# Gating scale and shift on GpSimd moved behind the wait for the second block's probabilities

## The diff under test

GpSimd's wait for `pn_done` of the second block (block 1) stood between the scale and shift of the gating values and the lows of piece 8. Now it stands ahead of the scale and shift, which so run directly ahead of the lows of pieces 8 and 9. No operation is added or removed.

```diff
                 pool.wait_ge(gvar_set, l + 1)
                 pool.tensor_tensor(rstd, ve, mhalf, ALU.pow).then_inc(grstd_set, 1)
 
+                pool.wait_ge(pn_done, TT * l + 2)
                 pool.wait_ge(gvh_set, l + 1)
                 pool.wait_ge(row_in, 16 * (l + 1))
                 for i, op in ((0, ALU.mult), (1, ALU.add)):
                     link(pool.tensor_tensor(gv, gv, rowm[:, GM * i:GM * i + GM].unsqueeze(1).broadcast_to([P, TT, GM]), op))
                 pool.sem_inc(gvn_set, 1)
-                pool.wait_ge(pn_done, TT * l + 2)
                 piece_lows(l, 8)
                 piece_lows(l, 9)
```

## The program it belongs to

```python
h = x @ w_in + b_in
c = silu(layer_norm(causal_depthwise_conv(a * sigmoid(g), conv_w, conv_b), ...))   # 256 channels
att = sliding_window_sink_attention(q, k, v, sinks)                                # 8 heads of 64
gm = spatial_gating(gelu(h[..., OFF_GMLP:]), gmlp_ln_g, gmlp_ln_b, w_s, b_s)       # 256 channels
out = concatenate([c, att, gm]) @ w_out + b_out

def spatial_gating(z, ln_g, ln_b, w_s, b_s):
    u = z[..., :GMLP_WIDTH]
    v = layer_norm(z[..., GMLP_WIDTH:], ln_g, ln_b)      # (v - mean) * rstd * ln_g + ln_b
    sv = einsum('hij,bsjhc->bsihc', masked_w, v_blocks) + b_s
    return u * sv
```

## Where the time went without the edit

| what | value |
|---|---|
| median of 3 runs | 943.93 us (942.88 to 945.69) |
| the profiled execution | 938.3 us, span 936.5 us |
| PE busy | 867.4 us (93%) |
| DVE (VectorE) busy | 403.8 us (43%) |
| POOL (GpSimd) busy | 300.3 us (32%) |
| ACT (ScalarE) busy | 253.6 us (27%) |
| chain that ended last, by engine | PE 65%, DVE 20%, DMA 10%, issue 2%, ACT 2%, POOL 0% |

### Profiler output for the unedited kernel

The page is one execution under the profiler, slowest core; times in us unless marked ns, Lnnn a source line. Parts: engine busy times, 40 slices in busy tenths (PEclk is TensorE's granted clock), DMA queues, the critical chain, the costliest instruction groups (busy, mean ns, idle before and its releaser), DMA issues.

```text
span 936.5 us, 15865 instructions
## 1 busy us (share of the span) xinstructions
PE 867.4 (93%) x5987; PEld 570.8 (61%) x5987; DVE 403.8 (43%) x924; ACT 253.6 (27%) x473; POOL 300.3 (32%) x223
## 2 busy tenths in 40 slices
PE   6999799889999998999999997998899999979995
PEld 5877578755555554555488776787555555545551
DVE  5997746732111111111559977467321111111126
ACT  5324842301111111111233248423012111111111
POOL 0632446222222221221534324462222222212233
PEclk9999899979999999999999998999799999999998
DMA  9761067799999999996814210677999999999955
GB/s 322 279 226 56 11 266 308 283 416 405 404 407 401 408 406 406 403 396 196 178 38 135 91 55 9 265 311 293 416 399 346 400 406 405 408 408 399 401 146 163
DMA packets 66278, 273.33 MB, mean 292 GB/s; under 512 B 8722, under 2 KB 24242, under 8 KB 41136
## 3 DMA queue, kind: packets, MB, share of 16 engines
q1 hardware_dynamic: 53792, 247.14, 66.1%
q0 software_dynamic: 12432, 25.41, 11.2%
HBM read 256.83 MB, written 22.02 MB: 298 GB/s over the span
## 4 chain that ended last, share of the span: by engine, by line
PE 65%; DVE 20%; DMA 10%; issue 2%; ACT 2%; POOL 0%; DVEq 0%; SPq 0%; ACTq 0%; POOLq 0%
PE bank L790 28%; PE bank L445 15%; PE bank L796 14%; DMA w_down<-in_exp_w_down 8%; DVE bank L1168 8%; PE bank L773 2%; DVE xTl L1137 2%; DMA moemem<-x_rows,first_tok 2%; DVE w_gate L1144 1%; PE bank L780 1%; PE bank L840 1%; PE bank L783 1%; DVE w_gate L1145 1%; DVE w_down L1143 1%; DVE xtok L1299 1%
## 5 line engine op out<-in xcount | busy, mean ns | idle before, releaser
L1414 DVE TENSOR_TENSOR moemem<-bank,moemem 64x128 f32<-64x128 f32 x172 | 48.3, 281 | 309.1 <-ACT moemem L1046 306.4
L1634 POOL DMA_INDIRECT moemem<-x_rows,gather_idx x43 | 44.9, 1045 | 284.5 <-DVE moemem L1428 260.4
L790 PE MATMUL bank<-w_up,moemem 128*64 128x256 f32 x1088 | 126.5, 386 | 2.2 <-DMA w_up<-in_exp_w_wide 2.2
L1581 POOL TENSOR_TENSOR wl<-w_gate,wh 128x2048 fp32r<-128x2048 f32 x17 | 78.0, 4590 | 126.4 <-ACT wh L909 98.4
L445 PE MATMUL bank<-xTh,wh 128*128 128x512 f32 (+1 forms) x256 | 101.1, 395 | 11.2 <-DVE xTl L1137 9.9
L790 PEld LDWEIGHTS bank<-w_up,moemem 128*64 128x64 f32 x1088 | 79.6, 140 | 47.1 <-issue 10.6
L1046 ACT ACTIVATE moemem<-bank 64x256 f32<-64x256 f32 x86 | 32.7, 381 | 246.3 <-PE bank L790 246.3
L445 PE MATMUL bank<-xTl,wh 128*128 128x512 f32 (+1 forms) x256 | 95.4, 373 | 0.0
L445 PE MATMUL bank<-xTh,wl 128*128 128x512 f32 (+1 forms) x256 | 95.2, 372 | 0.0
L1628 POOL DMA_INDIRECT y_rows<-moemem,scatter_idx x44 | 71.0, 1614 | 62.3 <-ACT moemem L1051 54.5
L790 PE MATMUL bank<-w_gate,moemem 128*64 128x256 f32 x736 | 83.4, 379 | 3.7 <-DMA w_gate<-in_exp_w_wide 3.7
(11 more groups left out here) (227 smaller groups left out, 1278.9 us busy)
## 6 DMA issues: line engine op xcount, KB each, us to landing
w_up<-in_exp_w_wide SPq DMA_DIRECT2D x24, 2048.0 KB
w_gate<-in_exp_w_wide SPq DMA_DIRECT2D x16, 2048.0 KB, 20.6
w_down<-in_exp_w_down SPq DMA_DIRECT2D x16, 2048.0 KB, 25.1
w_down<-in_exp_w_wide SPq DMA_DIRECT2D x8, 2048.0 KB
w_gate<-in_exp_w_down SPq DMA_DIRECT2D x8, 2048.0 KB
xtok<-in_exp_w_wide SPq DMA_DIRECT2D x8, 2048.0 KB, 24.4
moex<-in_exp_w_wide SPq DMA_DIRECT2D x8, 2048.0 KB
moew<-in_exp_w_down SPq DMA_DIRECT2D x8, 2048.0 KB
```

The source lines that it names most:

```text
L790: return [pe.matmul(bank[i][CH * n:CH * n + CH, 0:256], x, w[:, 512 * n + 256 * i:512 * n + 256 * i + 256], start=(k == 0), stop=(k == KD ...
L1414: dve.tensor_tensor(he[CH * b:CH * b + CH, P * i:P * i + P], bank[i][0:CH, P * b:P * b + P], silu[:, 256 * i + P * b:256 * i + P * b + P], ...
L1581: pool.tensor_tensor(wl[(n + l) % SLOTS][:, :], wraw[n % 2], wh[(n + l) % SLOTS][:, :].bitcast(F32), ALU.subtract)\
L1634: return pool.indirect_dma_start(to, None, x1_halves[l], bass.IndirectOffsetOnAxis(ap=rows[:, :], axis=0), bounds_check=2 * T - 1, oob_is_ ...
```

## Forecast, written ahead of the run

The prediction took the attention path (VectorE's softmax normalisation, TensorE's turning of the probabilities, output products) to set the end. A delay of 2.8 us in each of two layers, 5.6 us, gave 949.5 us, range 945.8 to 952.0.

## Timing with the edit

The edit cost 1.3% of the run time.

The changed kernel takes 957.27 us (median of 4 runs, 952.83 to 959.85) against 944.79 us of the kernel before beside it: ratio 1.0128, 95% interval 1.0099 to 1.0157, so about 12.5 us slower, where the forecast was 5.6 us. The profiled execution took 952.83 us, with a span of 951.0 us. Events in the first layer lie up to 0.8 us later in it than in the trace of before even ahead of the change, so distances are compared and not clock readings.

A forecast was written before the change was run, and what follows sets the result against it.

The forecast's parts named there:

- the side: Whole kernel: the change makes it slower, chance 0.78, against 0.15 for the same and 0.07 for faster.
- how VectorE is held up: VectorE's subtractions and third-block normalisation fall into GpSimd's gating and lows (108.15 to about 117.5), ending near 120.2, not 117.32.
- the earlier collision: VectorE's 128x8 operation beside GpSimd's second gating operation; its removal finishes the second block's probabilities 1.9 us earlier.
- the products' own time: TensorE behind 117.38 us: chain almost all TensorE without slack, third block's turn moving by 2.8 us.
- the same pattern: Second layer, at 571.39 us: the first layer's 2.8 us loss occurs again, 2 x 2.8 = 5.6 us.
- The gating product: TensorE, ahead of the third block's turn: its input is there at 112.9 us, before the 113.87 at which it ran.
- the first delay: First layer: third block's normalisation ends near 120.2 us instead of 117.32, moving TensorE's turn by 2.8 us.

## Afterwards

### Why the prediction was wrong

**The main cause.** The change runs GpSimd's gating (4.8 us) directly ahead of its lows of piece 8 (4.7 us), just when VectorE has a pair of subtractions to do whose inputs lie in SBUF; the pair waited for both and took 6.93 us instead of 2.75. VectorE's third-block normalisation ends 4.57 us later, counted from the second block's, in both layers. TensorE, which waits for it, then works at 1.2 instead of 2.4 GHz, and the turn of the third block and the 18 output products behind it take 2.7 and 2.9 us longer. With the lows held back until VectorE was done, and the gating left where the change put it, the kernel took 945.98 us, as before (ratio 1.0019, interval 0.9996 to 1.0041). With TensorE kept busy by products that nobody reads, the changed kernel took 950.81 us instead of 957.27. The first run shows that the two in a row are the cause, the second that about half of the loss is the clock.

**What held: the side, and how VectorE is held up.** The prediction had GpSimd hold VectorE up through gating and lows in one go, so that the normalisation, two subtractions included, ends 2.8 us later net. In the first layer that was 4.57 us lost by the two in a row, less 1.89 won because the earlier collision was gone, or 2.7 us. That VectorE might slip one subtraction in between without changing the sum was seen too (the pair ended 0.54 us behind the lows instead of 1.16, the lows took 4.74 us instead of 4.52). The trace of before had all of it: a 128x8 operation with two SBUF inputs that took 2.07 us instead of 0.17 and ended 0.03 us after GpSimd's did, while a subtraction with an input in PSUM took 0.69 us beside the lows. The Trainium skill, "SBUF — State Buffer", section "SBUF: two separate sides", states that the pair of ports is an exclusive lock, held for a whole instruction, for which a VectorE operation with two SBUF inputs and a GpSimd operation contend; the trace agrees, with the 2.07 us and with the 6.93 us that the pair of subtractions took after the change.

**The step that failed: the products' own time.** The prediction moved the turn of the third block by 2.8 us and called what is behind it "almost all TensorE, which has no slack". From that it took that the end moves by the same, as if those products kept their length. They did not: 1.97 instead of 1.09 us for the turn, 5.97 and 6.10 instead of 4.11 for the 18 products, together 5.6 us in the two layers, which is nearly half of the loss. The trace of before gave the warning. The granted clock was 0.50 from 110 to 115 us, after a wait of 5.05 us, and the products of that stretch ran at twice their time (1.97 us for a turn that took 1.09 later). The question to put was whether the clock would still be back for the third block once TensorE's waits were longer. After the change it waited another 1.27 us for the gating values and 3.31 us for the third block, and the clock stayed at half until 126 us; in the second layer it came back in a wait of 3.65 us and was at half again (0.50 from 595 to 600 us) for the products behind it. The delay of VectorE without any change to GpSimd bears it out: 3.7 us of delay in each layer cost 955.88 against 944.73 us, 11.2 us and not 7.4. The Trainium skill, "TensorE: Matmul & The Clock Gate", section "HAM oscillation — how this bites in real kernels", describes waits between groups of products that send the next group off at the slow clock; the trace agrees, with 0.50 granted from 110 to 126 us.

**A term mis-sized: the second layer.** The prediction said "the same pattern" on the strength of a gating operation of the same length there, and doubled the first layer's sum. The collision that the change removes had cost 1.9 us in the first layer but only 0.5 in the second, where VectorE reached its small operation at 575.56, 0.6 us before the gating ended. So the second layer's delay is 4.0 us and not 2.8. That is 1.2 us of the miss, read from the traces; the run with the change in the second layer alone (951.44 us, a loss of 5.0 to 9.6 us) agrees with it but is too coarse to prove it.

**The gating product.** The prediction had its input ready before the time at which it had run, so that it would not hold TensorE's row up. The gating ended as forecast, 13.3 us behind the start of GpSimd's second power operation, and the product itself ran 13.43 us behind that mark in the first layer instead of 14.23. In the second layer it ran later than before, 14.82 us instead of 13.63. In both it was done ahead of the third block, for which TensorE then waited 3.31 and 3.65 us, so it did not set the end. What the prediction did not see is that TensorE reached this product sooner and waited 1.27 and 1.26 us for it, one more gap in a stretch at the slow clock.

**The sum.** Delay 2.7 and 4.0 us, clock 2.7 and 2.9 us: 12.3 us, against 12.5 us measured. The forecast of 949.5 us had the first delay, and 1.2 us too little of the second, and nothing of the clock, so the 957.27 us lie above its range of 945.8 to 952.0.

### What to carry to other kernels

Where one engine's wait grows ahead of a run of products, read the granted clock of the stretch before and ask whether it will still be at full speed behind the wait; here the clock cost 5.6 us on top of a delay of 6.7. Two long GpSimd operations in a row were nearly one long hold here for VectorE's operations with two SBUF inputs (one of the pair got through between them), so look at what VectorE wants during the whole stretch, and put a wait for its critical operation between them; the later of the two can then meet the next such operation, as the lows did here (3.3 us instead of 0.17). A pattern seen in one layer is checked in the other by the row that collides, not by the one that causes the collision.

### What the hardware showed beyond that

VectorE, waiting while GpSimd ran gating and lows back to back, got one of its two subtractions in between them and then waited for the whole of the lows. GpSimd's rows show a gap of only 0.18 us there, and its lows took 0.22 us longer than before. So one subtraction of about 0.6 us got through, and no more.

Products that nobody reads brought a gain of 6.5 us (957.27 to 950.81) on top of a bad order, just by standing in waits of TensorE of 1.3 us and of 3.3 to 3.7 us in each layer. Whether they would help the kernel before, which has a wait of 5 us at the same place, was not tried.
